# Eight-core two-block layer: a long convolution cut into four channel groups and started among the hyena slots

## The chip, the cores and the metric

The program runs on all 8 cores of one Trainium2 chip. The metric is the device time in microseconds of the slowest core. A core has TensorE (PE, matmuls; PEld its weight loads), VectorE (DVE), ScalarE (ACT), GpSimd (POOL) and SyncE (SP, which issues most of the loads), and 16 DMA engines. Each of them works through its own queue in program order. Engines wait for one another through semaphores.

## The reference

The layer has two blocks over 256 tokens of 1024 channels. The first (retention, sparse attention, convolutional feed-forward) is not touched. The second is a mixer of a gated recurrence and a hyena convolution, and behind it a product-key expert layer that gathers rows of two tables. What matters here is the hyena branch:

```python
hy = centred_short_conv(hy, conv_w, conv_b)
x0, x1, v = jnp.split(hy, 3, axis=-1)
y_b = x0 * bidirectional_fftconv(v * x1, h_f, h_b, hyena_bias)
y_b = jnp.einsum('blc,cd->bld', y_b, w_branch_b)
g_a, g_b = jnp.split(gates, N_BRANCHES, axis=-1)
merged = jax.nn.sigmoid(g_a) * y_a + jax.nn.sigmoid(g_b) * y_b
return jnp.einsum('bld,de->ble', merged, w_out)
```

The convolution runs along the tokens with a kernel spectrum per channel: transform u = v * x1, multiply by the spectrum, transform back.

## The kernel before

Weights are streamed from memory in slots of two halves (512 KB each). Slots for work on all 256 tokens ("full" slots: eight called hyena, eight called decay) have their halves rounded by ScalarE (L1772, the cast) and the rest subtracted by GpSimd (L1311), and TensorE multiplies the high and low parts. "Own" slots are used for the 32 tokens that a core owns, or for a few more, in plain fp32: x0, query, gate_b, output_gate, gate_a, branch_b, value, branch_a, out, peer. `SECOND` is the order of use, `OWN_BEHIND` the order in which SyncE issues the loads, `PLACES_OF` where each own slot lies and so what has to be finished before it can be loaded.

Through the hyena slots, TensorE multiplies slot s, ScalarE copies the low products out (L849) and applies the middle tap (L854), VectorE adds (L997) and applies the outer taps (L1006), and from slot 4 on forms two channel tiles of u (L1012). At slots 5 and 6 VectorE also forms the core's own x0 columns (L1022 to L1029). The decay slots give the recurrence its forget gates. For each, ScalarE takes two sigmoids (L880, L881) and a scaled copy (L886), function `take_decays`, and VectorE makes keys: two copies (L1036, L1037), two scans (L1043), a product (L1047), function `keyed`. The levels (`level`) and the far scores behind them need the keys of all eight slots.

The convolution before is done once for all 1024 channels, behind decay slot 0: 16 transposes of u (L670), a forward product for the real and one for the imaginary part (`spectrum`, behind decay slots 1 and 2), VectorE's products with the kernel spectrum in rows of 2048 (L1064 to L1073), and behind decay slot 6 the inverse for the own tokens (`convolved`). Its rows are copied, transposed (L615) and multiplied by x0 (L1094) after decay slot 7, and four branch_b slots follow, one ahead of each level.

Every matmul is recorded at the helper's line, L1246. A plain fp32 matmul stands in the trace as two records.

Of the kernel before, what the change touches and what calls it, by code (L numbers as in the profile page):

```python
# [27 lines left out]
O_REP, O_MASK, O_IND, O_IOTA, O_IDFT, O_WIN, O_GN = 0, 128, 448, 960, 976, 1104, 1138  # L28
# [12 lines left out]
def beside(full, own):  # L41
# [5 lines left out]
OWN_LATER = slots("output_gate", 4) + slots("gate_a", 4)  # L47
BESIDE_HYENA = [OWN_FIRST[a:b] for a, b in ((0, 2), (2, 4), (4, 5), (5, 7), (7, 9), (9, 10), (10, 11), (11, 12))]
SECOND = (beside(slots("hyena", 8), BESIDE_HYENA) + beside(slots("decay", 8), [[slot] for slot in OWN_LATER])
          + [slot for name in ("branch_b", "value", "branch_a", "out") for slot in slots(name, 4)] + slots("peer", 8))  # L50
# [24 lines left out]
def zone(*units):  # L75
# [7 lines left out]
             ("output_gate", 0): zone(10, 11), ("output_gate", 1): zone(2, 3), ("output_gate", 2): zone(14, 15),  # L83
             ("output_gate", 3): zone(26, 27), ("gate_a", 0): zone(16, 17), ("gate_a", 1): zone(28, 29),
             ("gate_a", 2): zone(23, 30), ("gate_a", 3): (14, 15), ("branch_b", 0): zone(32, 33),
             ("branch_b", 1): zone(18, 19), ("branch_b", 2): zone(2, 3), ("branch_b", 3): zone(14, 15),
             ("value", 0): zone(6, 7), ("value", 1): zone(24, 25), ("value", 2): zone(16, 17), ("value", 3): zone(28, 29),
             ("branch_a", 0): zone(23, 30), ("branch_a", 1): (14, 15), ("branch_a", 2): (0, 1), ("branch_a", 3): (2, 3),
             ("out", 0): (4, 5), ("out", 1): (6, 7), ("out", 2): (10, 11), ("out", 3): (12, 13),
             ("peer", 0): zone(0, 1), ("peer", 1): zone(2, 3), ("peer", 2): zone(6, 7), ("peer", 3): zone(24, 25),  # L90
             ("peer", 4): zone(16, 17), ("peer", 5): (14, 15), ("peer", 6): (0, 1), ("peer", 7): (2, 3)}
# [3 lines left out]
DATA_GONE = ((("gate_b", 1), 0, "kernel_spectrum", 2), (("output_gate", 1), 0, "kernel_spectrum", 4), (("gate_a", 2), 0, "xn_transposed", 12),  # L95
# [49 lines left out]
def issue_order():  # L145
# [8 lines left out]
    for full in slots("hyena", 8) + slots("decay", 8):  # L154
        for slot in [full] + OWN_BEHIND.get(full, []):
# [5 lines left out]


TOGETHER = ([[p] for p in range(RING)] + [[6, 7], [10, 11], [12, 13], [14, 15]]
            + [zone(*units) for units in ((16, 17), (2, 3), (28, 29), (14, 15), (6, 7), (26, 27, 24, 25), (23, 30), (32, 33),
                                          (18, 19), (10, 11, 0, 1))])


# [2339 lines left out]
```

## Time and profile before

| | us |
|---|---|
| median of 3 runs | 696.58 |
| lowest and highest run | 682.48, 697.15 |
| profiled execution | 683.4 |
| its span on the slowest core (2) | 681.6 |
| spans of the eight cores | 668.2 to 681.6 |
| TensorE, VectorE, ScalarE, GpSimd busy | 561.6, 360.6, 303.0, 399.6 |

The profile is of one execution. Busy times are those of the slowest core. The chain of waits gives TensorE 62% of the span and DMA 18%. The stretch that the change touches lies from 367 to 562 us. In a timeline row, the bracket at the end is the engine's idle time just before, and what ended it.

### The profile page before, as it was taken

How to read it: one execution, taken by the hardware profiler on the slowest of the kernel's cores; microseconds unless marked ns; L12 is line 12 of the kernel's file. 1: busy time of each engine (PE TensorE's matmuls, PEld its weight loads, DVE VectorE, ACT ScalarE, POOL GpSimd, SP SyncE). 2: the span in 40 equal slices, each digit the busy share in tenths (PEclk: the TensorE clock that was granted, in tenths of full speed). 3: DMA queues.
4: the chain of work that ended last, by engine and by line, in shares of the span. 5: the costliest groups of instructions: out<-in, count | busy, mean ns of one | idle time of the engine just before them, and what ended most of it. 6: DMA issues, size and time to landing. Idle time of an engine off the chain costs nothing.

```text
span 681.6 us, 10332 instructions; the slowest of 8 cores (668.2 to 681.6 us)
## 1 busy us (share of the span) xinstructions
PE 561.6 (82%) x4084; PEld 435.6 (64%) x4084; DVE 360.6 (53%) x739; ACT 303.0 (44%) x501; POOL 399.6 (59%) x224
## 2 busy tenths in 40 slices
PE   3999999999999999999998999899977873132225
PEld 3778798876988788888875577788854541010101
DVE  3265465706456666566666224759972029934340
ACT  5471765847554655556566354656621212100001
POOL 3789562263978899889952564667600006775430
PEclk9899999999999999999997999999987997555557
DMA  8879631182899999997665599948969967999992
GB/s 242 245 217 308 192 124 63 63 250 90 245 292 294 282 276 276 274 288 235 187 196 161 139 344 306 301 139 256 306 195 328 297 255 212 323 336 329 320 368 92
DMA packets 44355, 164.37 MB, mean 241 GB/s; under 512 B 5188, under 2 KB 5588, under 8 KB 43284
## 3 DMA queue, kind: packets, MB, share of 16 engines
q1 hardware_dynamic: 32532, 116.75, 56.0%
q0 software_dynamic: 11344, 44.36, 19.4%
q10 hardware_dynamic: 432, 2.62, 1.1%
q8 instruction: 32, 0.52, 0.3%
q14 instruction: 15, 0.12, 0.1%
HBM read 162.53 MB, written 1.18 MB: 240 GB/s over the span
## 4 chain that ended last, share of the span: by engine, by line
PE 62%; DMA 18%; DVE 10%; ACT 4%; issue 3%; POOL 2%; DVEq 0%; SPq 0%; POOLq 0%
PE ps L1246 60%; DMA ring<-in_stream 6%; DMA big<-in_peer_u,big 3%; DMA big<-in_peer_v,big 3%; DMA high_ring<-in_peer_v,big 3%; DMA big<-in_filt 1%; POOL big L562 1%; DVE ps L2294 1%; PE ps L1546 1%; DMA x<-in_x 1%; POOL ring_lo L1311 1%; DVE big L1225 1%; ACT ring_hi L1772 1%; DVE big L1006 0%; DVE big L2039 0%
## 5 line engine op out<-in xcount | busy, mean ns | idle before, releaser
L1311 POOL TENSOR_TENSOR ring_lo<-ring,ring_hi 128x1024 fp32r<-128x1024 f32 x128 | 312.6, 2464 | 134.1 <-ACT ring_hi L1772 133.7
L1246 PE MATMUL ps<-h_both,ring_hi 128*128 128x512 f32 (+1 forms) x800 | 221.2, 348 | 2.7 <-DVE ffn_lo L2302 1.4
L1772 ACT CAST ring_hi<-ring 128x1024 fp32r<-128x1024 f32 x128 | 132.7, 1050 | 106.9 <-DMA ring<-in_stream 85.2
L1246 PE MATMUL ps<-h_both,ring_lo 128*128 128x256 f32 x608 | 171.5, 282 | 0.0
L1246 PE MATMUL ps<-big 128*32 128x256 f32 (+13 forms) x1052 | 96.1, 393 | 89.9 <-DMA big<-in_peer_v,big 51.6
L1246 PEld LDWEIGHTS ps<-h_both,ring_hi 128*128 128x128 f32 x800 | 138.8, 191 | 30.0 <-issue 8.6
L1246 PEld LDWEIGHTS ps<-big 128*32 128x32 f32 (+6 forms) x1052 | 55.9, 150 | 126.1 <-DMA big<-in_peer_v,big 47.4
L1246 PEld LDWEIGHTS ps<-h_both,ring_lo 128*128 128x128 f32 x608 | 116.1, 191 | 0.3
L1246 PE MATMUL ps<-ring_hi,h_both 128*128 128x512 f32 (+1 forms) x320 | 83.6, 346 | 0.5 <-POOL ring_lo L1311 0.5
L1246 PEld LDWEIGHTS ps<-ring_hi,h_both 128*128 128x128 f32 x320 | 56.7, 193 | 10.1 <-issue 2.2
L1225 DVE CUSTOM_DVE_ANT_0 big<-big,ps 128x1024 f32<-128x1024 f32 x32 | 37.5, 1217 | 41.5 <-DMA big<-in_peer_u,big 41.5
L1246 PE MATMUL ps<-ring_lo,h_both 128*128 128x512 f32 (+1 forms) x160 | 54.7, 342 | 0.0
L562 POOL DMA_INDIRECT big<-in_peer_u,big x32 | 30.1, 939 | 41.8 <-DVE big L1159 29.1
L2289 DVE SCALAR_TENSOR_TENSOR big<-ps,vecs,big 128x255 f32<-128x255 f32 (+1 forms) x88 | 36.4, 475 | 26.8 <-ACT big L1985 26.8
L2294 DVE TENSOR_TENSOR ps<-big 128x256 f32<-128x256 f32 x22 | 43.1, 1959 | 12.6 <-ACT big L1967 11.2
L1246 PE MATMUL ps<-big,aux 128*32 128x256 f32 (+2 forms) x352 | 46.1, 432 | 2.1 <-DVE big L1006 2.1
L966 ACT ACTIVATE big<-big,stat 128x8 f32<-128x8 f32 x4 | 1.2, 300 | 86.2 <-DVE big L1225 86.2
L562 POOL DMA_INDIRECT big<-in_peer_v,big x28 | 26.2, 937 | 17.0 <-issue 10.7
L1246 PE MATMUL ps<-ring_hi,ffn_hi 128*128 128x512 f32 x88 | 34.5, 392 | 0.0
L1246 PE MATMUL ps<-ring_hi,ffn_lo 128*128 128x512 f32 x88 | 34.4, 390 | 0.0
L1246 PE MATMUL ps<-ring_lo,ffn_hi 128*128 128x512 f32 x88 | 34.3, 390 | 0.0
L1246 PEld LDWEIGHTS ps<-ring_lo,h_both 128*128 128x128 f32 x160 | 30.9, 193 | 3.1
(300 smaller groups left out, 644.7 us busy)
## 6 DMA issues: line engine op xcount, KB each, us to landing
ring<-in_stream SPq DMA_DIRECT2D x142, 512.0 KB, 6.5
big<-in_stream SPq DMA_DIRECT2D x66, 512.0 KB, 8.0
high_ring<-in_stream SPq DMA_DIRECT2D x10, 512.0 KB, 10.3
big<-in_cmp_values POOLq DMA_DIRECT2D x2, 1024.0 KB, 9.1
x<-in_x SPq DMA_DIRECT2D x2, 512.0 KB, 4.8
big<-in_fdecay POOLq DMA_DIRECT2D x1, 1024.0 KB, 6.5
big<-in_w POOLq DMA_DIRECT2D x1, 1024.0 KB, 5.6
wrow<-in_post POOLq DMA_DIRECT2D x2, 512.0 KB, 8.4
```

The lines of the kernel that those rows point to most:

```text
L562: pool.indirect_dma_start(TILES[TILE_OF[n]], None, dram["peer_" + table], bass.IndirectOffsetOnAxis(EXPERT_ROW[:, k:k + 1], 0)).then_inc(g ...
L966: A.activation(ACTS[:, 8 * b:8 * b + 8], DOTS[:, 8 * b:8 * b + 8], ACT.Gelu_apprx_tanh, scale=rstd).then_inc(S["picks_act"], 1)
L1225: V.tensor_tensor_reduce(out=u_rows, in0=u_rows, in1=ps[:, 6:8, :].rearrange("p a b -> p (a b)"), scale=1.0, scalar=0.0, op0=ALU.mult, op1 ...
L1246: return nc.tensor.matmul(out, lhsT, rhs, start=start, stop=stop, skip_group_check=True)
L1311: P.tensor_tensor(rest_place(h), raw_place(h), rounded_place(h).bitcast(fp32), ALU.subtract).then_inc(S["split_lo"], 1)
L1546: last = nc.tensor.transpose(ps[:, n // 4 if qt else u % 2, (n % 4) * 128:(n % 4 + 1) * 128], SM[:, u % 2, r, jt * 128:(jt + 1) * 128], id ...
L1772: A.copy(rounded_place(h), raw_place(h)).then_inc(S["split_hi"], 1)
L2289: V.scalar_tensor_tensor(y, ffn_place(i, j)[:, 0:SEQ - s], vecs[:, bass.ds(col, 1)], y, ALU.mult, ALU.add).then_inc(S["ffn_tap"] if tap el ...
L2294: V.tensor_tensor(gated, CONV[:, i % 2, 0, :], CONV[:, i % 2, 1, :], ALU.mult).then_inc(S["ffn_product"], 1)
```

## The change

The convolution is done in four groups of 256 channels (two channel tiles each). Group g goes through its steps on TensorE at full slot 5 + g (transposes), 6 + g (forward), 7 + g (inverse), 8 + g (channel sums), where slots 8 and on are the decay slots. ScalarE copies between them (`spectral_copies`), VectorE multiplies by the spectrum (`spectral_products`) and, in `branch_rows`, multiplies the result by x0. The inverse now gives the rows of the own tokens in a form that two small matmuls per group bring into columns, so the transposes behind decay slot 7 are gone. Two gate_a slots and the branch_b slots change places: branch_b 0 and 1 stand beside decay slots 6 and 7, 2 and 3 right behind them, gate_a 2 ahead of the transposes of the scores, gate_a 3 behind the value slots. Four own slots move by a place or so among the hyena slots.

```diff
+            def u_transposes(g):
+                pe.wait_ge(S["u_ready"], g + 1)
...
+            def forward(g):
+                pe.wait_ge(S["ut_copied"], g + 1)
+                if g:
+                    pe.wait_ge(S["y_spectrum"], g)
...
+                for part in range(2):
+                    for odd in range(2):
+                        last = mm(ps[:, 5 + part, odd * 256:(odd + 1) * 256], DFT[:, part * 2 + odd, :],
+                                  UT[:, odd * 256:(odd + 1) * 256])
+            def inverse(g):
+                pe.wait_ge(S["y_spectrum"], g + 1)
+                if g:
+                    pe.wait_ge(S["yb_ready"], g)
...
+                for n in range(2):
+                    for j in range(4):
...
+                        last = mm(ps[j * OWN:(j + 1) * OWN, 7, 0:256], IDFT[:, table, :], rows[:, part, end, :], n == 0, n == 1)
+            def channel_sums(g):
+                pe.wait_ge(S["u_spectrum_copied"], spectral("rows", g))
+                for c in range(2):
+                    last = mm(ps[:, 7, 256 + c * OWN:256 + (c + 1) * OWN], YP[:, tile(c)], rep[:, 0:OWN])
+                last.then_inc(S["spectrum_product"], 1)
+            def spectral_steps(slot):
+                for step, after in ((channel_sums, 8), (inverse, 7), (forward, 6), (u_transposes, 5)):
+                    if 0 <= slot - after < 4:
+                        step(slot - after)
...
+            for j in range(8):
+                if j < 3:
+                    pe.wait_ge(S["hy_dve"], (14, 16, 16)[j])
+                else:
+                    pe.wait_ge(S["channels_taken"], j - 2)
                 channels(j, j % 3)
+                spectral_steps(8 + j)
+                if j < 4:
+                    own_step("output_gate", j, 3, own)
+                elif j < 6:
+                    own_step("gate_a", j - 4, 3, own)
+                else:
+                    branch_step(j - 6)
...
+            def spectral_copies(slot):
+                g = slot - 7
+                if 0 <= g < 4:
+                    act.wait_ge(S["spectrum_product"], spectral("inverse", g))
+                    A.copy(YP, ps[:, 7, 0:256]).then_inc(S["u_spectrum_copied"], 1)
...
+            for j in range(8):
+                take_decays(j, LF, KF if j < 4 else KB)
+                spectral_copies(8 + j)
...
+            def spectral_products(g):
...
+                V.tensor_tensor(U[:, :, 0, :], even, ODD, ALU.add)
+                step(V.tensor_tensor(U[:, :, 1, :], even, ODD, ALU.subtract))
...
+                V.tensor_tensor(U, U, KI[:, :, columns].unsqueeze(1).broadcast_to([128, 2, 2, 256]), ALU.mult).then_inc(S["y_spectrum"], 1)
+            def branch_rows(g):
+                dve.wait_ge(S["spectrum_product"], spectral("channels", g))
+                V.tensor_tensor(YBO[:, 2 * g:2 * g + 2, :], ps[:, 7, 256:256 + 2 * OWN].rearrange("p (c t) -> p c t", c=2),
+                                X0O[:, 2 * g:2 * g + 2, :], ALU.mult).then_inc(S["yb_ready"], 1)
...
-            for j in range(2, 7):
+            for j in range(7):
                 keyed(j)
+                branch_rows(j)
+                spectral_products(j + 2)
...
+            branch_step(2)
+            branch_step(3)
+            pe.wait_ge(S["channels_taken"], 7)
             level(0)
             level(1)
...
-            for n in range(4):
-                own_step("branch_b", n, 2, lambda k: YBO[:, k, :])
-                level(n + 2)
+            for n in range(2, 6):
+                level(n)
             far_scores()
+            own_step("gate_a", 2, 3, own)
             scores_transposed()
```

TensorE's queue behind the product of decay slot 0, before (`ring_hi`, `ring_lo` are the rounded and rest parts of the weights, `aux` with 32x256 the own columns of an own slot; L670 the transposes of u):

```order
L1246 MATMUL ps<-h_both,ring_lo 128x256
L1246 MATMUL ps<-big,aux 32x256 [waits slot_arrived_19,hy_dve]
L1246 MATMUL ps<-big,aux 32x256 x3
L1246 MATMUL ps<-big,aux 32x256 [waits slot_arrived_19]
...
L670 MATMUL ps<-identity,big 128x128 [waits u_ready,x0_ready,rows_taken]
L670 MATMUL ps<-identity,big 128x128 x15
L1246 MATMUL ps<-h_both,ring_hi 128x256 [waits split_lo,split_hi]
```

The same place in the changed kernel, where L1289 is the matmul helper's line and L641 the transposes:

```order
L1289 MATMUL ps<-h_both,ring_lo 128x256
L1289 MATMUL ps<-aux,big 128x32 [waits u_spectrum_copied]
L1289 MATMUL ps<-aux,big 128x32
L1289 MATMUL ps<-big,aux 32x256 [waits yb_ready,y_spectrum]
L1289 MATMUL ps<-big,aux 32x256 x7
L1289 MATMUL ps<-big,aux 128x256 [waits y_spectrum,ut_copied]
L1289 MATMUL ps<-big,aux 128x256 x3
L641 MATMUL ps<-identity,big 128x128 [waits ut_copied,u_ready]
L641 MATMUL ps<-identity,big 128x128 x3
L1289 MATMUL ps<-big,aux 32x256 [waits slot_arrived_10]
...
L1289 MATMUL ps<-h_both,ring_hi 128x256 [waits split_lo,split_hi,hy_dve]
```

Between the decay product and the own slot there now stand the channel sums of group 0, the inverse of group 1 with its wait for yb_ready, the forward group 2 and the transposes of group 3.

VectorE's queue around the keys of decay slot 1, before (L1036 to L1047 the keys, L1057 and L1058 the sum and difference of the forward products, L1064 a product with the spectrum):

```order
L1047 TENSOR_TENSOR big<-big 128x2x255
L1057 TENSOR_TENSOR big<-ps,big 128x1024 [waits u_spectrum_copied]
L1058 TENSOR_TENSOR big<-ps,big 128x1024 [waits dve_step]
L1036 ISA [waits decays_ready,u_ready]
L1036 COPY big<-big 128x64
...
L1046 MEMSET big 128x2 [waits dve_step]
L1047 TENSOR_TENSOR big<-big 128x2x255
L1064 TENSOR_TENSOR big<-big 128x2048
```

VectorE's queue from the product of u in hyena slot 7 on, in the changed kernel (L1051 to L1055 are the products with the spectrum, L1107 to L1118 the keys, L1062 the branch rows):

```order
L1084 TENSOR_TENSOR big<-big 128x512 [waits hy_dve]
L1051 TENSOR_TENSOR big<-ps,big 128x2x256 [waits spectrum_product,u_spectrum_copied]
...
L1055 TENSOR_TENSOR big<-big 128x1024
L1107 ISA [waits decays_ready]
L1107 COPY big<-big 128x64
...
L1108 COPY big<-big 128x64
L1114 SCALAR_TENSOR_TENSOR big<-big,aux 128x255 [waits dve_step]
...
L1117 MEMSET big 128x2 [waits dve_step]
L1118 TENSOR_TENSOR big<-big 128x2x255
L1062 TENSOR_TENSOR big<-ps,big 128x64 [waits spectrum_product]
L1051 TENSOR_TENSOR big<-ps,big 128x2x256 [waits spectrum_product,u_spectrum_copied]
```

Before, the keys stood among products 1024 and 2048 wide, and the branch product (L1094) came once, behind the keys of all slots; now one stands behind the keys of each of the first four decay slots.

## Rows read from the trace of the kernel before

**Rows 1.** The cores: span from first to last instruction, mean granted TensorE clock.
```profile
core 2: 681.6 us, clock 0.898
```

**Rows 2.** Waits of TensorE, 362 to 562 us: total, times, longest.
```profile
PE ps L1246 <- DVE big L1086: 4.4, 1, 4.4
...
PE ps L615 <- DVE big L1131: 2.1, 1, 2.1
PE ps L1246 <- DVE big L1006: 2.1, 1, 2.1
```

**Rows 3.** Windows: window, length, busy PE, PEld, DVE, ACT, POOL, clock, DMA, GB/s.
```profile
438.00:441.00 3.00, 0.91 (x15) 0.48 (x17) 2.31 (x5) 2.97 (x5) 0.00 (x0) 1.00 1.00 365
441.00:500.00 59.00, 59.00 (x511) 49.28 (x504) 48.03 (x62) 32.48 (x47) 36.47 (x14) 1.00 0.72 230
...
505.00:511.00 6.00, 4.94 (x114) 2.87 (x118) 4.34 (x16) 1.70 (x3) 0.00 (x0) 0.50 1.00 312
```

**Rows 4.** Timeline of TensorE: start, length, what, count, idle before and releaser.
```profile
410.33 1.55 PE L1246 MATMUL ps<-aux,big 34*128 34x34 f32 x16
...
440.36 1.07 PE L1246 MATMUL ps<-big,aux 128*32 128x256 f32 x16 [2.10 <-DVE big L1006]
441.37 2.18 PE L670 MATMUL ps<-identity,big 128*128 128x128 f32 x16
...
449.23 4.70 PE L1246 MATMUL ps<-big,aux 128*32 128x256 f32 x24
...
492.16 1.93 PE L1246 MATMUL ps<-big,aux 128*32 128x256 f32 x32
...
499.96 1.07 PE L1246 MATMUL ps<-high_ring,aux 128*32 128x256 f32 x16
505.47 0.87 PE L1246 MATMUL ps<-big 128*32 128x32 f32 x48 [4.44 <-DVE big L1086]
506.27 0.69 PE L615 MATMUL ps<-identity,big 128*128 128x128 f32 x2
507.55 7.05 PE L1246 MATMUL ps<-big 128*32 128x256 f32 x192 [0.59 <-DVE big L1094]
```

**Rows 5.** Timelines of VectorE, and in the last row of GpSimd.
```profile
428.55 1.65 DVE L1006 SCALAR_TENSOR_TENSOR big<-ps,vecs,big 128x255 f32<-128x255 f32 x4 [1.17 <-ACT big L854]
...
431.48 2.60 DVE L1027 TENSOR_TENSOR big<-big,vecs 128x256 f32<-128x256 f32 x1
434.00 0.41 DVE L1028 TENSOR_TENSOR big<-big 128x256 f32<-128x256 f32 x1
...
436.88 0.69 DVE L997 TENSOR_TENSOR ps<-ps,big 128x512 f32<-128x512 f32 x1
...
466.24 2.28 DVE L1065 TENSOR_TENSOR big<-big 128x2048 f32<-128x2048 f32 x1
...
431.28 2.52 POOL L1311 TENSOR_TENSOR ring_lo<-ring,ring_hi 128x1024 fp32r<-128x1024 f32 x1 [0.27 <-ACT ring_hi L1772]
```

**Rows 6.** Timeline of ScalarE behind decay slots 1 and 7.
```profile
449.39 1.04 ACT L1772 CAST ring_hi<-ring 128x1024 fp32r<-128x1024 f32 x1 [1.83 <-PE ps L1246]
...
500.07 0.60 ACT L880 ACTIVATE big<-ps 128x512 f32<-128x512 f32 x1 [5.54 <-PE ps L1246]
```

**Rows 7.** Timeline of VectorE: keys of decay slot 2 (first row) and 7.
```profile
485.50 2.12 DVE L1036 COPY big<-big 128x64 f32 x1
...
502.42 0.20 DVE L1036 COPY big<-big 128x64 f32 x1 [2.92 <-ACT big L886]
...
504.06 0.68 DVE L1047 TENSOR_TENSOR big<-big 128x510 f32<-128x510 f32 x1
```

**Rows 8.** Timeline of VectorE: first, fourth and fifth of five level updates.
```profile
507.86 0.76 DVE L1107 TENSOR_TENSOR big<-big 128x256 f32<-128x256 f32 x2
...
513.33 0.76 DVE L1107 TENSOR_TENSOR big<-big 128x256 f32<-128x256 f32 x2 [0.19 <-PE ps L1246]
...
514.68 0.76 DVE L1107 TENSOR_TENSOR big<-big 128x256 f32<-128x256 f32 x2 [0.19 <-PE ps L1246]
```

More of the change, by code:

```diff
@@ L46 @@
 OWN_FIRST = slots("x0", 4) + slots("query", 4) + slots("gate_b", 4)
[L47 to L50, printed above, removed]
+BESIDE_HYENA = [OWN_FIRST[a:b] for a, b in ((0, 2), (2, 4), (4, 6), (6, 8), (8, 9), (9, 11), (11, 12), (12, 12))]
+BESIDE_DECAYS = [[slot] for slot in slots("output_gate", 4) + slots("gate_a", 2) + slots("branch_b", 2)]
+SECOND = (beside(slots("hyena", 8), BESIDE_HYENA) + beside(slots("decay", 8), BESIDE_DECAYS)
+          + slots("branch_b", 4)[2:] + slots("gate_a", 3)[2:] + slots("value", 4) + slots("gate_a", 4)[3:]
+          + [slot for name in ("branch_a", "out") for slot in slots(name, 4)] + slots("peer", 8))
 SLOT = {slot: W_SECOND + n for n, slot in enumerate(SECOND)}
@@ L99 @@
[L99 to L103 removed]
+DATA_GONE = ((("gate_b", 1), 0, "kernel_spectrum", 2), (("output_gate", 0), 0, "kernel_spectrum", 4),
+             (("branch_b", 3), 0, "u_ready", 4), (("value", 1), 0, "y_spectrum", 4), (("peer", 2), 0, "keys_ready", 8))
@@ new lines @@
+OWN_BEHIND = {("hyena", 2): slots("output_gate", 2), ("hyena", 4): [("output_gate", 2), ("gate_a", 0)],
+              ("hyena", 5): [("output_gate", 3), ("gate_a", 1)], ("hyena", 6): [("branch_b", 0)],
+              ("decay", 0): [("branch_b", 1)], ("decay", 1): [("branch_b", 2)], ("decay", 3): [("gate_a", 2), ("branch_b", 3)],
+              ("decay", 4): [("value", 0)], ("decay", 5): [("value", 2), ("value", 1)],
+              ("decay", 7): [("value", 3), ("gate_a", 3)] + [slot for name in ("branch_a", "out") for slot in slots(name, 4)]
+              + slots("peer", 8)}
@@ L247, with in_order, spectral @@
  squares_spread row_queries_copied columns_transposed""".split()
+def in_order(steps):
+    return [(name, slot - after) for slot in range(16) for name, after in steps if 0 <= slot - after < 4]
+SPECTRAL_PE = in_order((("channels", 8), ("inverse", 7), ("forward", 6)))
+SPECTRAL_ACT = in_order((("rows", 7), ("odd", 6)))
+def spectral(name, group):
+    steps = SPECTRAL_PE if (name, group) in SPECTRAL_PE else SPECTRAL_ACT
+    return steps.index((name, group)) + 1
 def build(nc, dram):
@@ L697, in level, with busy @@
+            def busy(count):
+                for _ in range(count):
+                    mm(ps[:, 2, 0:256], ident[:, :], aux[:, 0:256])
             def level(n):
@@ new lines, in act_second @@
+            for s in range(3):
+                hyena(s)
+            act.wait_ge(S["half_multiplied"], 2 * SLOT["x0", 3] + 2)
+            for j in range(2):
+                rows = slice(64 * j, 64 * j + WINDOW)
+                A.copy(X0T[rows, :], ps[rows, 4, :]).then_inc(S["operand_copied"], 1)
+            for s in range(3, 8):
+                hyena(s)
+                spectral_copies(s)
+                if s == 3:
+                    take_rows("query", 6, QTOK, ACT.Silu)
+                if s == 6:
+                    take_rows("gate_b", 7, GBT, ACT.Sigmoid)
```

265 lines of the change are left out of this document (103 added, 162 removed).

## The prediction, made before the result was known

> **What bounds the kernel now.** I read the cores first, then the waits of TensorE, then its timeline from 362 to 562 us, and only then the other engines where TensorE waits for them or will. The slowest core spans 681.6 us [rows 1]; all cores run the same program, and the profiled execution took 683.4 us. The median of the three runs shown, 696.58, lies 13.2 above that, their lowest, 682.48, beside it; my sum is made on 683.4.
>
> The change touches the stretch from the first hyena slot (367.5 us) to the output projection (about 560). There the chain of waits runs through TensorE. Its waits in these 200 us are few, and the longest three are 4.4, 2.1 and 2.1 us [rows 2]: 4.4 for the keys of the last decay slot (VectorE L1086), 2.1 for the group norm (L1131), 2.1 for VectorE's short convolution of the last hyena slot (L1006). Between 441 and 500 us TensorE is busy 59.00 of 59.00 us at a granted clock of 1.00, and the DMA share is 0.72 [rows 3]. So in this stretch what TensorE executes costs its full price, what VectorE does is free as long as TensorE does not wait for it, and VectorE has a backlog that costs nothing: the 2048-wide L1065 runs at 466.24 [rows 5], the keys of decay slot 2 start only at 485.50 [rows 7], while TensorE goes on with the decay slots.
>
> **The change, part by part.**
>
> *A. TensorE's own work.* Before, the convolution is 16 transposes (2.18 us), two forward products of 3.63 us each (the row of 4.70 us less its own slot of 1.07), one inverse of 16 matmuls 256 wide (32 records, 1.93 us), and the transpose of its rows (0.69 us) [rows 4]. The change keeps the transposes and the columns of the forward products (16 matmuls of 256 for 8 of 512), needs 32 inverse matmuls for 16, at 1.93 us per 16 of this form: +1.93. It adds 8 matmuls against a 32-wide identity; the nearest row is the 8 window matmuls of 34 columns, 1.55 us. The row transpose goes, -0.69. Together +2.8 us, all on TensorE and so on the path.
>
> *B. The slot of hyena 7.* Before, TensorE stands 2.10 us because VectorE is late [rows 4]. VectorE's x0 sums hold it: L1027 takes 2.60 us where its neighbour of the same size, L1028, takes 0.41 [rows 5]. The change puts a 256-channel product behind these sums: two operations of 512 with a PSUM operand (0.69 each, as L997 [rows 5]) and two of 1024 with both operands in SBUF, 1.14 each as half of L1065's 2.28 [rows 5], 3.7 in all. TensorE's inverse of group 0 stands behind hyena 7 and waits for it. By then TensorE is 4.0 later than before (a forward group 1.8, two groups of transposes 1.1, one more own slot 1.07), so at about 435.1. VectorE finished the sums at about 436.9 before, as L997 starts: with the same collisions the product is ready at 440.6; L1029, from 434.4 to 436.9, collided like L1027, and with neither collision it would be 4.3 earlier. I take the middle, 438.5, a stall of 3.4 in place of 2.1: +1.3. Bounds: no stall, -2.1; one of 6, +4.
>
> *C. A round trip in each of decay slots 0, 1 and 2.* This is the term that decides. Behind the decay product, TensorE now has the channel sums of group j and then the inverse of group j+1, and that waits for yb_ready. Only VectorE's branch product of group j raises it, and it stands behind the keys of decay slot j, which need ScalarE's sigmoids, which need the decay product that TensorE has just finished. So in three slots TensorE stands for a whole trip TensorE, ScalarE, VectorE, TensorE, and everything on its queue stands behind it: the forward group, transposes, the output gate slot and the next decay product. The trace of before has this trip once, in decay slot 7: the product ends as the own slot starts, 499.96 [rows 4], ScalarE starts at 500.07 [rows 6], and VectorE's last key product ends at 504.06 + 0.68 = 504.74 [rows 7]: 4.78 us. In slots 0 to 2 ScalarE first rounds a weight half that had to wait for the same product: 1.04 us, as at 449.39 [rows 6]. The branch product is 64 elements wide, 0.20 us by the 64-wide copy [rows 7]; 0.1 for the handovers. That is 6.1, less 0.4 of channel sums that run meanwhile (two of the eight of A): 5.7. Three times: +17.2. Bounds: without the rounding 4.7 each, 14.0; if a GpSimd operation falls into each trip's keys, 2.5 more each, as at L1027 against the GpSimd row of 431.28 [rows 5], 24.7.
>
> The own slots cannot fill these stalls, because they stand behind them in program order. Before, no wait of TensorE in slots 0 to 3 named these keys, so those of slot 2 could start as late as 485.50 [rows 7].
>
> The Trainium skill ("SBUF — State Buffer", section "SBUF: two separate sides") states that VectorE with two SBUF inputs and GpSimd take a shared port pair in turn, each for a whole instruction. The rows fit: the four L1006, with a PSUM operand, run at 0.41 each beside GpSimd, L1027 with two SBUF inputs takes 2.60 [rows 5]. By that rule alone the keys would pay in every trip, and C would be its upper end, 24.7. I don't take it, because ScalarE's casts release GpSimd early enough: the second cast ends 1.1 us after the product, GpSimd's 2.5 us run ends some 0.4 us after the sigmoids, and no third half is rounded before the next slot.
>
> *D. TensorE's clock after a stall.* After the idle of 4.44 us at 501 to 505.5, the granted clock reads 0.50 from 505 to 511 (1.2 of 2.4 GHz), after 1.00 in the stretch ahead [rows 3]. A stall of 5.7 us is longer, so I expect such a stretch behind each of the three. Full work for 6 us at half clock loses 3; part of the stretch falls into the stall itself. I take 2.5 each, +7.5. Bounds: 0, since from 438 to 441, with the 2.10 us idle in it, the clock is at 1.00, and in the row behind it too [rows 3], and 10 where the low clock holds for longer.
>
> *E. The tail.* Three own slots now stand between the last decay product and the first level, for one before; they fill idle time only, since the level waits for the keys (5.5 us after the product in both). The transposed branch rows and the own slots between the levels are gone: VectorE's level updates start at 507.86 and 514.68, 6.82 us for four steps [rows 8]. The last step, 513.33 to 514.68, takes 1.35 and has almost no idle time left in it; four of these are 5.4: -1.4, and -0.6 for the transpose and its wait of 0.59 [rows 4]. Gate_a 3 goes into the wait of 2.1 for the group norm [rows 2] and gate_a 2 into that for the merged near scores; both cost nothing, and if those waits went they would cost 1.07 each. Against this, after the last decay product 16 slots are still to be fetched for 15, and DMA is at 1.00 and 312 GB/s there [rows 3], so 1.05 MB more is 3.4 us for the last expert query slots. I take -1.0, with bounds -3 and +2.
>
> Tables that GpSimd's queue loads later (the gain row, subkeys, the residual) I cost at nothing by themselves, since the work between value 3 and the similarities (four branch_a, four out and four query slots) hides them; what they add to a full DMA is within the upper bound of E. Slots issued in another order on SyncE's queue cost nothing either: TensorE waits for no DMA in this stretch [rows 2]; if that cover went, one slot late would be 3.4 us.
>
> **Sum:** 2.8 + 1.3 + 17.2 + 7.5 - 1.0 = +27.8, so 683.4 + 27.8 = 711.2, say 711. What follows the tail (expert choice, gathers) starts that much later and is moved one for one. A measurement of this kernel tells about 2%, 13.7 us, from no change.
>
> **Rivals.**
> 1. *The clock holds.* D is 0: 683.4 + 20.3 = 703.7. For it: at 438 to 440 it held. Against: after 4.44 us it did not. 0.17.
> 2. *GpSimd falls into the keys.* C is 24.7: 711 + 7.5 = 718. For it: L1027 and L1029. 0.15. The Trainium skill's rule on the shared ports, cited under C, would give this case.
> 3. *Not slower: the branch rows are ready when TensorE asks.* If VectorE got to the branch product before the decay product of its slot ended, C and D would vanish: 2.8 + 1.3 - 1.0 = +3.1, 686.5. It decides at a trip of less than the 0.4 us of channel sums. Against it: VectorE works in order, and the keys stand ahead. 0.08.
> 4. *Everything at its low end* (no rounding in the way, clock held, tail -3, A and B as taken): 2.8 + 1.3 + 14.0 - 3 = 15.1, 698.5; with B at its low end too 695, within 2%. 0.05.
> 5. *Faster:* the removed waits (2.1, 4.4, 0.6) are 7 us in all, so more than 2% has no source in these rows. 0.03.
>
> **Chances.** My forecast 0.52, the rivals 0.48. Slower by over 2%: forecast, 1, 2 and half of 4, 0.86; within 2% 0.11; faster 0.03. The range is from 698 (C at 14.0, D 0, tail -3) to 727 (B +4, C 24.7, D 10, tail +2). It also takes in that the median may stand 13 above the profiled execution again, 711 + 13 = 724.
>
> **What would show it.** C: on the slowest core's TensorE, three waits of 5 to 6 us for VectorE's 64-wide branch product, each right behind a decay product, spaced by some 16 us or more. B: a wait of 0 to 6 us for the second 1024-wide product behind hyena 7. D: a granted clock of 0.50 for some us behind each. E: no branch slots among the levels, and the way from the last decay product to the far scores about 2 us shorter. A: 64 inverse records of about 0.06 us each. I am wrong if the three waits are absent or under 2 us, or if TensorE waits for a DMA instead.

## The result and the profile after

| | before | after |
|---|---|---|
| median of 4 runs each, us | 691.32 | 721.52 |
| lowest and highest | 682.48, 697.15 | 714.67, 760.73 |
| profiled execution, us | 683.4 | 723.13 |
| its slowest core, us, and clock | 681.6, 0.898 | 721.3, 0.871 |

The ratio is 1.0544 with the interval [1.0389, 1.07]: slower, as forecast, and the 721.5 lies inside 698 to 727. The size is not the forecast's: 711 is 2.1% above the 696.58 that was known, and the ratio is 5.4%. On two later chips the same pair of kernels gave 1.0371 [1.0203, 1.054] and 1.0397 [1.0346, 1.0448]. The comparisons leave out executions in which one die runs slower than the other. What follows explains first the mechanism, then the gap.

The cores of the changed kernel (span, mean granted clock), to be set beside [rows 1]:

```profile
core 0: 705.8 us, clock 0.894
core 1: 698.7 us, clock 0.891
core 2: 717.0 us, clock 0.872
core 3: 721.3 us, clock 0.871
core 4: 712.1 us, clock 0.893
core 5: 703.0 us, clock 0.898
core 6: 709.7 us, clock 0.897
core 7: 708.2 us, clock 0.891
```

Cores 2 and 3 stand apart, at a lower clock. The other six average 706.2.

The waits of TensorE on core 3 from 362 to 610 us (total, times, longest), which answer to [rows 2]:

```profile
PE ps L1289 <- DVE big L1062: 17.0, 3, 5.7
PE ps L1289 <- DVE big L1150: 4.4, 4, 1.7
PE ps L1289 <- DVE big L1055: 2.8, 1, 2.8
PE ps L1289 <- DVE big L1132: 2.2, 1, 2.2
```

L1062 is the branch product of `branch_rows`: three waits, 17.0 us, for 17.2 forecast. L1055 is the last product with the spectrum, behind hyena 7: 2.8 for 3.4 forecast, where before it was 2.1 for L1006. L1150 are the updates between the levels, for which before TensorE waited once, 0.9 us; they come back under E below.

TensorE's timeline on that core (start, length, what, count, idle before and releaser) gives each wait its place, beside [rows 4]:

```profile
448.86 0.53 PE L1289 MATMUL ps<-aux,big 128*128 128x32 f32 x4
455.11 4.89 PE L1289 MATMUL ps<-big,aux 128*32 128x256 f32 x24 [5.72 <-DVE big L1062]
...
473.43 5.64 PE L1289 MATMUL ps<-big,aux 128*32 128x256 f32 x24 [5.66 <-DVE big L1062]
...
492.31 3.64 PE L1289 MATMUL ps<-big,aux 128*32 128x256 f32 x32 [5.66 <-DVE big L1062]
```

The inverse of group 1 stands right behind the channel sums and waits 5.72 us. What runs meanwhile is the trip: on ScalarE a rounding, then the decays; on VectorE the keys, then the branch product that releases TensorE. First ScalarE, then VectorE, same columns:

```profile
449.12 1.05 ACT L1815 CAST ring_hi<-ring 128x1024 fp32r<-128x1024 f32 x1 [1.83 <-PE ps L1289]
450.07 0.59 ACT L916 ACTIVATE big<-ps 128x512 f32<-128x512 f32 x1
450.56 0.59 ACT L917 ACTIVATE big<-ps 128x512 f32<-128x512 f32 x1
451.24 1.09 ACT L922 ACTIVATE big<-big,lower_bounds 128x256 f32<-128x256 f32 x2
```

```profile
452.48 0.19 DVE L1107 COPY big<-big 128x64 f32 x1 [5.04 <-ACT big L922]
...
452.84 1.27 DVE L1114 TENSOR_TENSOR_SCAN big<-big,aux 128x255 f32<-128x255 f32 x2
454.15 0.69 DVE L1118 TENSOR_TENSOR big<-big 128x510 f32<-128x510 f32 x1
...
454.75 0.22 DVE L1062 TENSOR_TENSOR big<-ps,big 128x64 f32<-128x64 f32 x1
```

Every link stands as forecast, the rounding of 1.05 us ahead of the decays included. VectorE had sat idle 5.04 us: it was early, and waited for ScalarE too.

Windows of core 3 (length, busy time of PE, PEld, DVE, ACT, POOL, then granted clock, DMA share, GB/s), to be set against [rows 3]:

```profile
441.00:500.00 59.00, 41.97 (x315) 34.01 (x315) 20.44 (x38) 17.60 (x29) 16.17 (x8) 0.83 0.40 123
```

```profile
455.00:462.00 7.00, 6.89 (x49) 4.54 (x50) 1.31 (x3) 1.45 (x3) 0.00 (x0) 0.71 0.00 0
...
474.00:480.00 6.00, 6.00 (x40) 3.31 (x32) 0.27 (x1) 0.96 (x2) 0.00 (x0) 0.54 0.02 8
...
492.00:498.00 6.00, 5.69 (x47) 3.73 (x48) 0.16 (x2) 0.37 (x1) 0.00 (x0) 0.61 0.25 62
504.00:540.00 36.00, 33.76 (x312) 29.26 (x315) 15.28 (x36) 17.35 (x27) 12.39 (x6) 0.81 0.51 167
```

In the 59 us in which TensorE had been busy throughout, with 511 matmuls, it is now busy 41.97 with 315. At each of the three waits the clock falls to its half level, on all eight cores, mostly for 6.8 us, of which 0.6 to 4.0 lie inside the wait and the rest behind it. The last row shows what no step of the prediction had: 36 us at 0.81, with TensorE busy 33.76 of them, on cores 2 and 3 only.

### The profile page after: what moved, and what is told of

It is laid out like the page before. It is cut to its first block, busy times and chain, and to the rows that moved or that the text cites. A ratio compares the mean times of both kernels' runs of the same rounds, so it can differ in the third digit from the quotient of the medians.

```text
span 721.3 us, 10478 instructions; the slowest of 8 cores (698.7 to 721.3 us)
## 1 busy us (share of the span) xinstructions
PE 578.5 (80%) x4146; PEld 447.8 (62%) x4146; DVE 340.7 (47%) x741; ACT 307.8 (43%) x511; POOL 395.6 (55%) x224
## 4 chain that ended last, share of the span: by engine, by line
PE 62%; DMA 18%; DVE 9%; ACT 5%; issue 3%; POOL 2%; DVEq 0%; SPq 0%; POOLq 0%; ACTq 0%
PE ps L1289 60%; DMA big<-in_peer_u,big 6%; DMA ring<-in_stream 5%; DMA high_ring<-in_peer_v,big 3%; DMA big<-in_peer_v,big 3%; POOL big L577 1%; ACT ring_hi L1815 1%; DMA big<-in_filt 1%; DMA x<-in_x 1%; PE ps L1589 1%; DVE ps L2305 1%; DVE big L1114 1%; DVE big L1268 1%; ACT big L922 1%; DVE big L2310 1%
## 5 line engine op out<-in xcount | busy, mean ns | idle before, releaser
L1354 POOL TENSOR_TENSOR ring_lo<-ring,ring_hi 128x1024 fp32r<-128x1024 f32 x128 | 309.4, 2436 | 173.1 <-ACT ring_hi L1815 172.5
L1289 PE MATMUL ps<-h_both,ring_hi 128*128 128x512 f32 (+1 forms) x800 | 222.7, 350 | 3.7 <-DVE ffn_lo L2345 1.9
L1289 PE MATMUL ps<-big 128*32 128x256 f32 (+13 forms) x1036 | 99.0, 414 | 92.3 <-DMA big<-in_peer_v,big 55.2
L1289 PE MATMUL ps<-h_both,ring_lo 128*128 128x256 f32 x608 | 172.6, 284 | 0.0
L1289 PEld LDWEIGHTS ps<-h_both,ring_hi 128*128 128x128 f32 x800 | 140.9, 195 | 30.7 <-issue 8.1
L1289 PEld LDWEIGHTS ps<-big 128*32 128x32 f32 (+6 forms) x1036 | 56.7, 156 | 128.9 <-DMA big<-in_peer_v,big 50.8
L1289 PEld LDWEIGHTS ps<-h_both,ring_lo 128*128 128x128 f32 x608 | 117.4, 193 | 0.3
L1289 PE MATMUL ps<-ring_hi,h_both 128*128 128x512 f32 (+1 forms) x320 | 82.7, 344 | 0.2 <-POOL ring_lo L1354 0.2
L1289 PE MATMUL ps<-big,aux 128*32 128x256 f32 (+3 forms) x400 | 56.3, 484 | 19.8 <-DVE big L1062 17.0
L1289 PEld LDWEIGHTS ps<-ring_hi,h_both 128*128 128x128 f32 x320 | 56.2, 192 | 9.1 <-issue 2.6
L1289 PE MATMUL ps<-ring_lo,h_both 128*128 128x512 f32 (+1 forms) x160 | 54.3, 339 | 0.0
L1289 PEld LDWEIGHTS ps<-big,aux 128*32 128x32 f32 (+2 forms) x400 | 25.6, 140 | 42.4 <-issue 33.9
L1289 PE MATMUL ps<-ring_hi,ffn_hi 128*128 128x512 f32 x88 | 35.2, 400 | 2.1 <-issue 2.1
L1289 PE MATMUL ps<-ring_lo,ffn_hi 128*128 128x512 f32 x88 | 35.0, 398 | 0.0
L1289 PE MATMUL ps<-ring_hi,ffn_lo 128*128 128x512 f32 x88 | 34.9, 397 | 0.0
```

Source lines behind the costliest of these rows:

```text
L1289: return nc.tensor.matmul(out, lhsT, rhs, start=start, stop=stop, skip_group_check=True)
L1354: P.tensor_tensor(rest_place(h), raw_place(h), rounded_place(h).bitcast(fp32), ALU.subtract).then_inc(S["split_lo"], 1)
```

## The experiments

Fifteen runs. The first four ran on one chip; `after_again` to `x0_early` on a second; `after_third` to `six_waits` on a third; the last three on a fourth. The expectations count only chips on which the changed kernel ran, the first being that of the result. Beside the ratio I use the **core mean**, the mean over the eight cores' spans in the compared executions. It scatters less than the slowest core, which is what the time measures, and the gathers of the experts make the cores differ.

### The wait itself

**branch_first**: VectorE does the branch product ahead of the keys; all else is the changed kernel.

```diff
             for j in range(7):
-                keyed(j)
                 branch_rows(j)
+                keyed(j)
```

> The changed kernel with one pair of lines swapped on VectorE: the branch product of group j ahead of the keys of decay slot j. Theory (the round trips and the half clock behind them are the loss): the three waits of 5.7 us shrink to under 1 us each and no stretch at half clock is left behind decay slots 0 to 2; against the changed kernel -17 for the waits and -9 for the clock, so about 3 us above the kernel before (ratio 1.00 to 1.01). Rival 1 (the low level of 0.81 seen on two cores comes from the grouped convolution itself): the waits go, but the slowest core keeps some 9 us, ratio 1.015 or more. Rival 2 (VectorE is late anyway, with the product of group j+1): waits of 3 us or more stay, ratio above 1.02.

Measured: ratio 0.9976 [0.9938, 1.0014], core mean +4.5 us. The two differ because in the compared executions of before the slowest core stood 10.9 us above the mean of the eight, and here 5.0. TensorE's waits, 362 to 562 us, and the busy window:

```profile
PE ps L1289 <- DVE big L1055: 2.8, 1, 2.8
...
PE ps L1289 <- DVE big L1062: 1.2, 3, 0.4
```

```profile
441.00:500.00 59.00, 57.77 (x522) 51.37 (x521) 28.33 (x49) 31.39 (x47) 30.63 (x14) 0.99 0.64 198
```

Two lines in another order take the three waits from 17.0 to 1.2 us and the clock of the stretch from 0.83 to 0.99. The round trip is the cause of most of the loss; 4.5 us of the core mean are left, and with them the wait of 2.8 us behind hyena 7 (L1055), which is not part of it. Neither rival of this run came: no wait of 3 us stayed, and the slowest core kept no 9 us.

**before_waits**: the kernel before, with TensorE made to wait for the decays of slots 0, 1 and 2; no convolution in groups.

```diff
             channels(0, 0)
+            pe.wait_ge(S["decays_ready"], 2)
...
             channels(1, 1)
+            pe.wait_ge(S["decays_ready"], 4)
...
             channels(2, 2)
+            pe.wait_ge(S["decays_ready"], 6)
```

> The kernel before with three waits added on TensorE: behind the products of decay slots 0, 1 and 2 it waits for ScalarE's decays of that slot. Expected waits from the rows of before: 6.2 us in slot 0 (in place of 2.1), 3.2 and 3.3 us in slots 1 and 2, +10.6 us. Theory (a stall costs more than its length only where it is long enough for the clock to fall): a half-clock stretch behind the first, worth 3 us, and perhaps none behind the short ones: +12 to +15, ratio 1.018 to 1.022. Rival (any stall brings the fall): +20, ratio 1.03. Rival (the low level of 0.81 comes with stalls of any kind): it shows here too, on two cores.

Measured: ratio 1.0216 [1.0108, 1.0323], core mean +18.0 (two executions). The waits, on core 4 of the profiled execution:

```profile
PE ps L1249 <- ACT big L889: 12.8, 3, 6.2
```

Over the eight cores these waits are 10.0 to 13.5 us, 11.9 on average, where before 0.3 were. So the kernel pays 18 for some 12 us of waiting, about 6 more, or 2 behind each wait; that is two executions, and they lie 4.4 us apart. Half-clock stretches of 3.4 and 6.8 us stand in the trace even behind waits of about 3.3, where I had expected perhaps none, so the cost lies between the 12 to 15 expected and the rival's 20. The loss doesn't need the new convolution.

### How much is the clock

**fill**: products of no use run where TensorE waited.

```diff
             def inverse(g):
...
+                if g:
+                    if g == 3:
+                        pe.wait_ge(S["channels_taken"], 1)
+                    for _ in range(11):
+                        mm(ps[:, g % 3, 0:256], ident[:, :], aux[:, 0:256])
                 pe.wait_ge(S["y_spectrum"], g + 1)
                 if g:
```

> The changed kernel with 11 matmuls of no use (256 wide, fp32, into a bank that is free) ahead of each of the three inverses that wait for the branch rows; they take 4.7 us of the 5.7 us wait and nothing of the result depends on them. Theory (TensorE's clock falls because it stands still): the remaining wait is about 1 us, the granted clock stays at 1.00 behind decay slots 0 to 2, and the kernel is 8 to 10 us faster than the changed kernel, ratio to the kernel before 1.035 to 1.045. Rival (the clock falls for another reason, or its fall costs nothing): ratio stays at 1.054.

Measured: 1.0216 [1.0149, 1.0284], core mean +21.3. The waits, the busy window, and TensorE's records behind the first wait:

```profile
PE ps L1294 <- DVE big L1067: 2.6, 3, 0.9
```

```profile
441.00:500.00 59.00, 56.43 (x459) 48.62 (x458) 18.04 (x37) 24.36 (x35) 23.63 (x11) 1.00 0.57 175
```

```profile
449.98 3.00 PE L1294 MATMUL ps<-big,aux 128*32 128x256 f32 x24 [0.89 <-DVE big L1067]
```

The clock stays at 1.00 where it had been 0.83. TensorE still comes out of the three places at about the same time as with the waits, so only the clock is saved. The records behind the three waits take 3.00, 3.00 and 1.94 us here, where they took 4.89, 5.64 and 3.64: 6.2 us less on core 3 of each. The ratio came out below what I had expected, which looked as if the clock were worth 3%. It was compared with a result from another chip. So:

**after_again** (the changed kernel), **fill_again**, **first_again** (as branch_first), on one chip.

> The changed kernel itself, beside the three below on one chip, so that each term comes by difference. Theory (three round trips of 5.7 us, the half clock behind each, nothing else): 1.028 to 1.034 of the kernel before on most cores, and the slowest core above that only where its clock is lower than the others'. Rival (the half clock, or a lower clock in the rest of the program, is worth far more than the 7.5 us forecast): 1.045 to 1.06 in most runs. In its profile the wait of the inverse for branch_rows is 17 us in three, and the granted clock is 0.50 for 6.8 us behind each; a stretch of 0.81 on a pair of cores in the tail comes back if the change brings it, and doesn't if it was chance.

> The changed kernel with eleven products of no use ahead of inverses 1 to 3, so that TensorE works where it waited 5.7 us (their results are not used). The difference to the changed kernel on this chip is the half clock and all that hangs on it. Theory: 7 to 11 us below the changed kernel, or 0.010 to 0.016 in the ratio. Rival (the clock costs more than forecast): 20 us or more below it, 0.03 in the ratio. Second rival (the clock costs nothing here): level with it.

> branch_rows ahead of keyed on VectorE, as before: no long wait behind the decays. The difference to the changed kernel is the round trips and the clock together, forecast 17.2 + 7.5 = 24.7 us or 0.035 in the ratio; with the rival 37 us or more, 0.053. Against the kernel before it is what is left: own work +2.8, the slot of hyena 7 +1.3 and the tail -5: 0.997 to 1.001.

Measured: 1.0371 [1.0203, 1.054], 1.0345 [1.0205, 1.0484] and 1.0056 [1.0001, 1.0111]; core means +25.8, +21.3 and +4.7. The intervals of the first two overlap widely, so the ratios alone don't part them. By the core mean the clock is worth 4.5 us (forecast 7.5, expected 7 to 11 here, rival 20), and waits and clock together 21.1 (forecast 24.7). The 4.5 is rough: the compared executions have core means of 707.6, 707.9 and 712.9 with the waits, and 704.0 to 706.1 with the fill. They don't overlap, which speaks against the second rival (the clock costs nothing), by little. The first rival is out: the 3% were a difference between chips. First_again's 1.0056 is above the 0.997 to 1.001 expected; A, B and E below say why.

**one_wait** puts the keys first in slot 1 alone, **six_waits** adds waits for the decays of slots 3, 4 and 5 to the changed kernel. They ran with **after_third** and **first_third** (as branch_first), so that none, one, three and six waits stand side by side.

```diff
+                if j == 1:
+                    keyed(j)
+                    branch_rows(j)
+                else:
+                    branch_rows(j)
+                    keyed(j)
```

```diff
                 channels(j, j % 3)
+                if 3 <= j < 6:
+                    pe.wait_ge(S["decays_ready"], 2 * j + 2)
                 spectral_steps(8 + j)
```

> The changed kernel on a further chip. First chip: 1.054, where a pair of cores had a mean clock of 0.865 to 0.872 in both runs that were compared; second chip: 1.037, where no such pair was in them, and 25.5 us more on an undisturbed core. Theory (the change costs 25 to 28 us everywhere; lower pairs come and go): 1.030 to 1.045, undisturbed cores 24 to 29 us above those of the kernel before. Rival (the change itself costs 37 us, and the second chip hid a part): 1.05 or more again.

> The order keyed ahead of branch_rows in the slot of decay 1 alone, elsewhere branch_rows first: one round trip in place of three. Theory (each is worth its wait of 5.7 us and the half clock behind it, together 6.9 on the second chip): one wait of 5.7 us, one stretch of 6.8 us at 0.50, and an undisturbed core 6 to 8 us longer than with none: ratio 1.008 to 1.014. Rival (the cost is not in proportion, for the first wait brings most of it): 1.02 or more.

> branch_rows first in all slots, no round trip: 0.997 to 1.006, as on the two chips before, and an undisturbed core 3 to 5 us above the kernel before. It is the zero from which the kernels with one, three and six waits are counted.

> The changed kernel with three more waits on TensorE, for the decays of slots 3, 4 and 5 behind their products. Theory: three more idle stretches of 4 us and three more of 3 to 7 us at 0.50 behind them, 17 to 21 us above the changed kernel on an undisturbed core, ratio 1.055 to 1.07. If such waits bring the lower clock (0.81) on pairs of cores, more of its runs hold a pair 0.02 below the rest than the 14 in 100 pairs of the kernels without them: 40 in 100 or more. If it comes by chance, 10 to 25 in 100.

TensorE's waits in one_wait (first row) and six_waits:

```profile
PE ps L1293 <- DVE big L1062: 6.5, 3, 5.7
```

```profile
PE ps L1291 <- DVE big L1064: 17.0, 3, 5.7
PE ps L1291 <- ACT big L924: 11.3, 3, 4.7
```

| waits | 0 | 1 | 3 | 6 |
|---|---|---|---|---|
| core mean above before, us | +5.3 | +13.5 | +27.8 | +45.6 |
| median time, us | 707.9 | 714.9 | 735.5 | 746.7 |

(Before: median 703.67, core mean 692.3. The core means are over the 4 or 5 executions of each kernel, 9 of before, that are within 2% of its quickest. Over those alone that a ratio would compare, 2, 1, 2 and 3 of them, the row reads +5.6, +12.2, +28.1, +46.0. A ratio was given for six_waits alone, 1.0605 [1.0465, 1.0745].) One wait costs 8.2 us, three cost 22.5, or 7.5 each, and the three shorter ones 17.8, or 5.9 for 3.8 of waiting. The cost is in proportion, about the wait and two us more. One_wait's 8.2 is just outside its 6 to 8; by its single compared execution it is 6.6. The question put with six_waits, whether waits bring the level of 0.81 to pairs of cores, could not be answered here, since on this chip every kernel has it.

### Another place for VectorE's work

**x0_last**: branch_first, and the sums of x0 on VectorE go behind the first spectral products of slot 7. **x0_early**: branch_first, and they go into the slot of hyena 5.

```diff
-                if s == 6:
+                spectral_products(s - 6)
+                if s == 7:
                     dve.wait_ge(S["x0_ready"], 1)
...
-                spectral_products(s - 6)
```

```diff
                     last.then_inc(S["x0_ready"], 1)
-                if s == 6:
                     dve.wait_ge(S["x0_ready"], 1)
```

> As branch_first, and the sums for the core's own x0 columns moved on VectorE from behind the convolution of hyena slot 6 to behind the products of group 1 in slot 7. Theory: the wait of 2.8 us behind hyena slot 7 goes too, so 2 to 3 us less than branch_first and level with the kernel before (ratio 0.995 to 1.005). Rival (VectorE only pays the same sums a slot later, and TensorE waits there): no difference from branch_first.

> branch_rows ahead of keyed, and the three sums of x0 (0.42 us each) moved from the slot of hyena 6 into that of hyena 5, where VectorE is idle 1.1 and 1.2 us between waits for ScalarE. TensorE's wait of 2.8 us for the first spectral products (behind line 1055) becomes 1.5 or less. Theory: 1.3 us less on the path, and up to 1.7 more where the 3.4 us at half clock behind it goes too: 0.993 to 0.997, 2 to 4 us under first_again. Rival (VectorE's product there collides with GpSimd again and takes 3.4 us in place of 1.2, whenever it starts): no gain, 0.997 to 1.000.

x0_last: compared executions of 698.34 and 701.31, too few for a ratio; core mean +7.7, for branch_first's +4.5. The wait for L1055 is gone, and this has come in its place:

```profile
PE ps L1289 <- DVE big L1062: 5.7, 3, 4.8
```

x0_early: 1.0067 [1.0018, 1.0117], no better than first_again's 1.0056; core mean +6.7, for +4.7. Its TensorE still waits 1.9 us, for L1055. VectorE and, in the second row, GpSimd, from the slot of hyena 5 on:

```profile
437.39 0.42 DVE L1097 TENSOR_TENSOR big<-big 128x256 f32<-128x256 f32 x1
437.68 2.38 POOL L1353 TENSOR_TENSOR ring_lo<-ring,ring_hi 128x1024 fp32r<-128x1024 f32 x1 [2.53 <-ACT ring_hi L1814]
437.84 2.50 DVE L1098 TENSOR_TENSOR big<-big 128x256 f32<-128x256 f32 x1
...
446.79 3.40 DVE L1055 TENSOR_TENSOR big<-big 128x1024 f32<-128x1024 f32 x1
```

Of three sums of equal size one takes 2.50 us, as L1027 did in [rows 5], now a slot earlier, and it starts just behind a GpSimd operation. The product L1055 for which TensorE waits takes 3.40 us, where its three fellows of the other groups take 1.22. So the collision with GpSimd meets other work than before, and the rivals of both runs were right. The Trainium skill ("SBUF — State Buffer", section "SBUF: two separate sides") has VectorE with two SBUF inputs and a GpSimd operation that reads SBUF take their shared port pair in turn, each for a whole instruction; 2.50 beside 0.42 agrees, but no run here takes GpSimd's work away.

### Two profiles from one chip

The first pair of profiles came from different executions of unknown luck, and 5.4% stood against a sum of 4.1%. **before_again** is the kernel before, run as an experiment, so that it leaves a profile on the same chip as **after_fourth** and **first_fourth** (as branch_first).

> The kernel before itself, with a profile of its own on the chip of the two below, so that each stage can be set against theirs. Ratio 1.00. The part behind the group norm's last product (line 1131) to the end was 140 us on the median core of the first profile, where the changed kernel has 145.6 to 146.5 on three chips. If that part comes to 144 to 147 here too, its length belongs to the execution; if it stays at 140 to 142 the change lengthens it.

> The changed kernel beside it. Theory: 31 to 33 us more up to the last keys, 2 to 3 less from there to the group norm's last product, nothing certain behind it: 27 to 31 us in all, ratio 1.035 to 1.045. Rival (the 5.6 us behind the group norm belong to the change): 33 to 36 us, 1.05.

> branch_rows first in all slots. Up to the last keys 8 to 10 us above the kernel before (own work 4.9, the waits behind hyena 7 and for the branch rows 1.9, a half clock there 0 to 1.7), tail and rest as in the changed kernel: 5 to 8 us, ratio 1.000 to 1.01.

Measured: 1.0036 [0.9999, 1.0073], 1.0397 [1.0346, 1.0448], 1.0063 [1.0031, 1.0094]; core means against before's 682.2: 681.3, 710.3, 687.9, so -0.9, +28.1, +5.7. The stages, in us, each the mean over eight cores of one profiled execution, by the starts of VectorE's own lines:

| stage | before | before_again | first_fourth | after_fourth | after |
|---|---|---|---|---|---|
| start to first hyena sum | 375.4 | 377.0 | 374.8 | 373.1 | 375.2 |
| to last hyena sum | 57.9 | 58.9 | 62.0 | 61.7 | 61.8 |
| to last key scan | 67.8 | 67.7 | 72.5 | 95.3 | 95.5 |
| to the group norm's last product | 33.9 | 32.1 | 32.1 | 32.0 | 32.3 |
| to the end | 141.5 | 144.2 | 145.3 | 146.3 | 144.8 |

The loss sits where the prediction put it: up to the last key scan the changed kernel takes 30.4 us more than before_again, and 22.5 of these go with the two swapped lines. Each column is one execution, though: the first stage, ahead of the change, already differs by 3.9 us (373.1 against 377.0). The part to the end, mostly expert gathers, was 141.5 in the first profile of before and is 144.2 here for the same kernel: most of its 3 to 5 us in the first comparison belonged to the execution. About 2 us (146.3 against 144.2) are left, in one execution each; whether they are the change's stays open.

## Why the forecast was right in kind and wrong in size

**The time it was put on, the step that failed.** The sum, +27.8, was laid on the profiled 683.4, with the note that the median stood 13 higher. It was the median that the sum had to start from, and the 13 us between the two stood in it at nothing. That execution was one of the quickest: of the first chip's runs of before two are 682.48 and 686.06, two 696.58 and 697.15, and the medians on the other four chips are 698.1, 701.9, 703.7 and 692.1. On the median of 696.58 the same sum gives 724.4, on 691.32 it gives 719.1; measured 721.52. I had the 13 us only in the range. The two medians are 30.2 us apart, so the sum itself was not far off. As a ratio, 711.2 / 683.4 = 1.041, beside 1.0397 and 1.0371 on the later chips and within the first interval. A difference read from traces belongs on the median, or is to be told as a ratio.

**The first ratio.** Both sides were unlucky. The quicker two executions of before were the ones compared, and in both of the changed kernel's some cores ran at a mean clock of 0.865 to 0.872, one pair in the first and two in the second, against 0.89 and more on most others. In the profiled one these cores read 0.81 in long stretches, and the slowest core is one of them: 721.3 against 706.2 on average of the other six. That makes some 15 us of excess, of which the usual gap between slowest core and mean, about 7 us, has to be taken off. No term had this level of the clock.

**Is the lower level the change's?** Not in the main. The kernel before has such pairs too: in 4 of its 13 executions beside branch_first, two cores stand at a mean clock of 0.842 to 0.868. The trace of before_waits has the level for 178 us on each of two cores. On the third chip every profiled kernel has the level for 109 to 238 us of each core's span, first_third too, which has no round trip. Two windows of its core 2:

```profile
40.00:80.00 40.00, 39.65 (x260) 29.80 (x260) 20.09 (x26) 13.92 (x19) 28.18 (x16) 0.83 0.73 247
100.00:400.00 300.00, 297.68 (x1584) 249.37 (x1585) 168.07 (x303) 169.82 (x274) 202.13 (x88) 0.91 0.69 210
```

That is ahead of anything the change touches, with TensorE busy 39.65 of 40. The kernel before ran there at a mean clock of 0.859 too. What brings it on one chip and not on another, and whether idle stretches make it somewhat more frequent, is open: the runs are too few to tell.

**C, the round trips: right.** 17.2 forecast, 17.0 measured, on all eight cores, by the chain forecast. Rivals 2 (24.7, GpSimd in each trip) and 3 (no wait) are out.

**D, the half clock: right in kind, too large.** It came behind all three waits, so rival 1 is out. Worth 4.5 by fill_again, 6.2 by the records in the trace of fill; by difference 5.3 to 6.7 (21.1 to 22.5 for waits and clock, less the 15.8 of waiting that branch_first removes). I had 7.5, with 2.5 for each stretch; 1.5 to 2.2 it is. The eight traces of the changed kernel fit this: outside the waits the half clock lasts 9.9 to 14.5 us in all, half of which is 5.0 to 7.3, an estimate of the loss where TensorE is busy throughout.

**A and B: both too small.** Forecast 4.1 together. A by the records between first hyena sum and last key scan, on a core that stays at full clock there, first for before, then for first_again:

```profile
L1246 PE MATMUL ps<-big,aux 128*128 128x512 f32 x16 | 7.4, 605 | 0.0
...
L670 PE MATMUL ps<-identity,big 128*128 128x128 f32 x16 | 2.2, 289 | 0.0
```

```profile
L1289 PE MATMUL ps<-big,aux 128*128 128x256 f32 x32 | 7.9, 391 | 1.0 <-issue 1.0
...
L1289 PE MATMUL ps<-big 128*32 128x256 f32 x64 | 3.9, 382 | 0.0
L641 PE MATMUL ps<-identity,big 128*128 128x128 f32 x16 | 2.5, 280 | 0.0
L1289 PE MATMUL ps<-aux,big 128*128 128x32 f32 x16 | 2.1, 255 | 0.0
```

Forward +0.5, inverses 3.9 for the 1.93 of [rows 4], +2.0, transposes +0.3, sums +2.1, the row transpose -0.7: +4.2, for 2.8. The sums cost 2.1 and not 1.55, and steps that I took as unchanged grow a little when cut into four. B: on core 2, from which I read it, the wait before was 2.1. But that core is the exception: of the other seven one waits 0.7 us there and six don't wait, 0.3 on average of the eight and 0.8 in before_again, while the changed kernel waits 2.8 on seven cores and 2.2 on one. So B is +2.0 to +2.4, for 1.3. Together 6.2 to 6.6, against 4.1. A wait on the slowest core alone is a poor guide to what the others do.

**E, the tail: the gain came and was lost again.** Forecast -1.7 to the group norm's last product, the row transpose included; by the table it is -0.1 on one chip, -1.6 between the first profiles. TensorE on core 5, first of after_fourth, then of before_again:

```profile
529.40 0.62 PE L1289 MATMUL ps<-big 128*32 128x32 f32 x48 [2.81 <-DVE big L1132]
...
537.91 3.64 PE L1289 MATMUL ps<-big 128*32 128x256 f32 x32 [0.88 <-DVE big L1150]
541.32 1.93 PE L1289 MATMUL ps<-big,aux 128*32 128x256 f32 x16
```

```profile
511.21 0.65 PE L1246 MATMUL ps<-big 128*32 128x32 f32 x48 [4.44 <-DVE big L1086]
...
521.50 2.26 PE L1246 MATMUL ps<-big 128*32 128x256 f32 x32 [0.89 <-DVE big L1107]
524.86 0.66 PE L734 MATMUL ps<-identity,big 128*128 128x128 f32 x4 [1.09 <-DVE big L1120]
```

From the first level to the far scores (the records of 128x256 x32) it takes 8.51 us for 10.29, so 1.8 of the 2.0 that I expected of the levels are there. With the branch slots gone TensorE waits between the levels, five times for L1150, 5.3 us in all. What was won is lost right behind: the far scores take 3.64 for 2.26, and gate_a 2, which I put at nothing because it fills a wait, takes 1.93 for a wait of 1.09. The group norm's own wait shrinks from 2.10 to 1.24, which gate_a 3 pays with 1.05. Less the 0.7 that A counts, E is +0.6 by the table, for -1.0. The far scores and gate_a 2 run at half clock, which now holds for 13.7 us in one stretch (10.2 on two cores), where before_again has 6.8; a later stretch of 3.4 us, behind the group norm, is on most cores of both. A window of 15 us in after_fourth, on core 5:

```profile
530.00:545.00 15.00, 8.94 (x183) 5.11 (x182) 6.96 (x25) 2.92 (x6) 0.00 (x0) 0.54 1.00 329
```

TensorE is busy 8.94 of 15 us, at 0.54. First_fourth has the 13.7 us too, so it does not hang on the round trips. That the branch slots between the levels, 1.07 us each, had kept the clock is argued and not shown: no run puts them back.

**The sum.** On the fourth chip C and D are 22.4 (710.3 - 687.9) for 24.7, and A, B and E 5.7 for 3.1. These two errors, -2.3 and +2.6, nearly cancel: 28.1 against 27.8. The total is better than its parts, and that is luck.

**A better version.** With the branch rows first the change costs 4.5 to 5.7 us of core mean on four chips, under 1% of the time (0.9976, 1.0056, 1.0063, of which the last two exclude 1), and gains nothing. None of the runs beats the kernel before.

## What to carry to other kernels

When a step is cut into groups, look at the in-order queue of the other engine: one small product behind a long chain (keys behind decays behind the product just issued) makes a full round trip of each group. Put what releases the busy engine first; here two swapped lines are worth 21.1 to 22.5 us. Lay a sum of differences on the median of the runs, not on the profiled execution, and on eight cores expect the slowest core to differ from the trace's other cores by about what you want to measure.

## What the runs showed of the hardware

- The granted clock has a third reading, 0.81, beside 1.00 and 0.50. It comes to cores in pairs (90 and 88 us on cores 2 and 3 of the changed kernel, none on the other two of their die), on one chip on all cores for 109 to 238 us. The core mean of the kernel before is 692.3 us there, against 682.2 on the fourth chip.
- Half-clock stretches have two usual lengths, 3.4 and 6.8 us, and come with idle times as short as 2.8 us on some cores (core 0 of the changed kernel, from 440.8 us) and not on others (core 3). In the runs with waits a loss of 1.5 to 2.5 us goes with one.
- The same program differs by 12 us in its median from chip to chip (691.3 to 703.7). Comparing ratios across chips misled me by some 1.5%.
